# Turning the last probability tile of each head group without TensorE

**Trace summary.** One profiled execution on the slowest core, in us unless ns is written; L12 is line 12 of the kernel. 1 busy time (PEld: TensorE's weight loads), 2 busy tenths in 40 slices (PEclk: granted clock), 3 DMA queues, 4 the chain that ended last, 5 costly groups with the idle time before them and its releaser, 6 DMA issues.

```text
span 1015.9 us, 13424 instructions
## 1 busy us (share of the span) xinstructions
PE 1007.2 (99%) x5127; PEld 835.9 (82%) x5127; DVE 638.2 (63%) x853; ACT 481.0 (47%) x825; POOL 115.9 (11%) x172
## 2 busy tenths in 40 slices
PE   9999999999999999999999999999999999999997
PEld 8888788878878887888888888998888888888886
DVE  6798898889879888542322333776666666632114
ACT  6668757755865778232211232644344344331121
POOL 6023003300410320000000030200000000000001
PEclk9999999999999999999999999999999999999999
DMA  6433541435344232423233426233243343232312
GB/s 205 142 119 131 167 118 54 155 125 145 95 166 125 94 130 79 135 83 124 83 110 97 165 83 190 60 84 83 83 121 85 83 122 84 83 125 85 123 42 83
DMA packets 119226, 113.36 MB, mean 112 GB/s; under 512 B 13999, under 2 KB 108811, under 8 KB 119179
## 3 DMA queue, kind: packets, MB, share of 16 engines
q1 hardware_dynamic: 119179, 112.72, 35.5%
HBM read 109.94 MB, written 2.77 MB: 111 GB/s over the span
## 4 chain that ended last, share of the span: by engine, by line
PE 89%; DVE 4%; ACT 3%; POOL 1%; DMA 1%; issue 1%; SPq 1%; DVEq 0%; POOLq 0%; ACTq 0%
PE ps L1476 21%; PE ps L1478 20%; PE ps L1477 20%; PE ps L1485 5%; PE ps L1483 5%; PE ps L1484 5%; PE ps L1604 3%; PE ps L1675 2%; PE ps L1676 2%; PE ps L1677 2%; PE ps L1800 2%; DVE conv L1105 1%; PE ps L1811 1%; DVE wlo L974 1%; PE ps L1640 1%
## 5 line engine op out<-in xcount | busy, mean ns | idle before, releaser
L974 DVE TENSOR_TENSOR wlo<-raw,whi 128x2048 fp32r<-128x2048 f32 (+2 forms) x82 | 184.0, 2245 | 200.4 <-ACT whi L535 200.0
L1476 PE MATMUL ps<-uhi,whi 128*128 128x512 f32 x768 | 301.3, 392 | 0.0
L1478 PE MATMUL ps<-uhi,wlo 128*128 128x512 f32 x768 | 299.0, 389 | 0.0
L1477 PE MATMUL ps<-ulo,whi 128*128 128x512 f32 x768 | 298.9, 389 | 0.0
L535 ACT ACTIVATE whi<-raw 128x2048 fp32r<-128x2048 f32 (+2 forms) x82 | 153.8, 1877 | 167.1 <-PE ps L1485 93.0
L1478 PEld LDWEIGHTS ps<-uhi,wlo 128*128 128x128 f32 x768 | 144.2, 188 | 30.3
L1476 PEld LDWEIGHTS ps<-uhi,whi 128*128 128x128 f32 x768 | 144.2, 188 | 30.1 <-issue 0.8
L1477 PEld LDWEIGHTS ps<-ulo,whi 128*128 128x128 f32 x768 | 144.3, 188 | 29.1
L1405 DVE SCALAR_TENSOR_TENSOR yT<-ps,fpar,yT 128x511 f32<-128x511 f32 x88 | 65.7, 749 | 36.6 <-ACT yT L931 35.0
L931 ACT ACTIVATE yT<-ps,fpar 128x512 f32<-128x512 f32 x44 | 34.1, 780 | 97.8 <-DVE fpar L1400 68.0
L1476 PE MATMUL ps<-rhi,whi 128*128 128x512 f32 x192 | 74.8, 390 | 0.0
(11 more groups left out here) (270 smaller groups left out, 1432.5 us busy)
## 6 DMA issues: line engine op xcount, KB each, us to landing
raw<-in_w_in_dram SPq DMA_DIRECT2D x24, 1024.0 KB
raw<-in_w_up_dram SPq DMA_DIRECT2D x44, 512.0 KB
raw<-in_w_down_dram SPq DMA_DIRECT2D x11, 1024.0 KB
sums_bc<-sum_rows_scratch SPq DMA_DIRECT2D x16, 512.0 KB, 3.9
raw<-in_w_ssd_out_dram SPq DMA_DIRECT2D x8, 1024.0 KB
raw<-in_w_in_dram SPq DMA_DIRECT2D x15, 512.0 KB
grow_bc<-sum_rows_scratch SPq DMA_DIRECT2D x12, 512.0 KB, 5.8
raw<-in_w_attn_out_dram SPq DMA_DIRECT2D x4, 1024.0 KB
```

The costliest lines, as they stand in the source:

```text
L974: dve.tensor_tensor(wlo[sl][:, 0:width] if into is None else into, raw[sl][:, 0:width], h.bitcast(F32), ALU.subtract).then_inc(s["lo_done" ...
L1476: pe.matmul(bank(b)[:, span], hi_[:, k, c], ah[:, span], start=first and k == ks[0], stop=False)
L1477: pe.matmul(bank(b)[:, span], hi_[:, k, c], al[:, span], start=False, stop=False)
L1478: ins = pe.matmul(bank(b)[:, span], lo_[:, k, c], ah[:, span], start=False, stop=last and k == ks[-1])
```

**Timings so far.**

- median of 3 runs: 1018.18 us (1018.18 to 1018.77)
- profiled execution, its time: 1017.64 us
- profiled execution, its span: 1015.9 us
- TensorE matmul busy: 1007.2 us, 99% of the span
- VectorE busy: 638.2 us, 63%
- ScalarE busy: 481.0 us, 47%
- GpSimd busy: 115.9 us, 11%
- granted TensorE clock: 0.998

**Computes.**

```python
scores = einsum('bcqgrd,bckgd->bcgrqk', qc, kb) * (1.0 / sqrt(HEAD_DIM))
probs = softmax(concatenate([where(valid, scores, -inf), sink], -1), -1)[..., :-1]
out = einsum('bcgrqk,bckgd->bcqgrd', probs, vb)
...
merged = sigmoid(g_a) * (out @ w_attn_out) + sigmoid(g_b) * (ssd @ w_ssd_out)
h = h + rmsnorm(merged @ w_out)
h = h + rmsnorm(ffn(h))
```

**Patch.** For t = 3 of every group, `turn_p` and the copy out of PSUM are gone. VectorE turns `probs` by 32 x 32 blocks into `xdtd` (free at that time) right after `divide`; the 16 blocks of each head are then put in their places in `pT` by 16 copies of 32 partitions x 4 x 32, eight on ScalarE and eight on GpSimd. `weigh_values` waits for all 16. Tiles 0 to 2 are turned as before.

```diff
+        def p_move(i, j):
+            of = xdtd[32 * i:32 * i + 32, :].rearrange("p (h j r) -> p h j r", h=QH, j=4)[:, :, j, :]
+            return pT[32 * j:32 * j + 32, :, 32 * i:32 * i + 32], of
+        P_MOVES = tuple((i, j) for i in range(4) for j in range(4))
+        P_ACT = 8
+        def p_turned(G, t):
+            return G * (NT - 1) + t
...
 GpSimd, at the end of a group:
+                pool.wait_ge(s["grown"], (G + 1) * (NT - 1))
+                pool.wait_ge(s["p_blocks"], G + 1)
+                pool.wait_ge(s["o_mm"], (G + 1) * NT - 1)
+                for i, j in P_MOVES[P_ACT:]:
+                    to, of = p_move(i, j)
+                    pool.tensor_copy(to, of).then_inc(s["p_moved"], 1)
...
 ScalarE, tile t:
                     if t == NT - 1:
                         hi_next(7, 4 * QKV if G < NG - 1 else BLK)
+                        act.wait_ge(s["p_blocks"], G + 1)
+                        act.wait_ge(s["o_mm"], T)
+                        for i, j in P_MOVES[0:P_ACT]:
+                            to, of = p_move(i, j)
+                            act.activation(to, of, ACT.Copy).then_inc(s["p_moved"], 1)
                         if G == NG - 1:
                             for k in O_ORDER[0:5]:
                                 split_o(k)
...
-                    act.wait_ge(s["pT_mm"], T + 1)
-                    act.activation(pT[:, :, :].rearrange("p h l -> p (h l)"), bank(4), ACT.Copy).then_inc(s["pT_sb"], 1)
                     if t < NT - 1:
+                        act.wait_ge(s["pT_mm"], p_turned(G, t) + 1)
+                        act.activation(pT[:, :, :].rearrange("p h l -> p (h l)"), bank(4), ACT.Copy).then_inc(s["pT_sb"], 1)
...
 VectorE, tile t:
                     divide()
+                    if t == NT - 1:
+                        dve.wait_ge(s["st_mm"], (G + 1) * (NT - 1))
+                        dve.wait_ge(s["p_ok"], T + 1)
+                        dve.transpose(xdtd[:, :], two(probs[:, :, :])).then_inc(s["p_blocks"], 1)
...
 TensorE, weigh_values:
-                pe.wait_ge(s["pT_sb"], T + 1)
+                if t < NT - 1:
+                    pe.wait_ge(s["pT_sb"], p_turned(G, t) + 1)
+                else:
+                    pe.wait_ge(s["p_moved"], len(P_MOVES) * (G + 1))
...
 TensorE, start of a group, and gate_a of the last one:
                     half_features(0, 1)
-                    turn_p(G - 1, NT - 1)
                     pe.wait_ge(s["y_done"], G * NT - 1)
...
                     diagonal(NG - 1, NT - 1)
-                    turn_p(NG - 1, NT - 1)
                 features(1, 0, 1, u).then_inc(s["blk_done"], 1)
```

More of the change, by code:

```diff
@@ L173, in hybrid_block @@
             "rows_ok", "rows_out", "sums_in", "grow_in", "fell", "lexp", "grown", "skip_ok", "cb_mm", "cbm_ok", "s_mm", "smx", "sexp", "p_ok", "z_mm", "ztanh", "zg_ok",
-            "m_ok", "pT_mm", "pT_sb", "off_mm", "scaled", "y_mm", "y_done", "xdt_ok", "xdtd_ok", "st_mm", "st_ok", "gated", "squared", "sq_ok",
+            "m_ok", "pT_mm", "pT_sb", "p_blocks", "p_moved", "off_mm", "scaled", "y_mm", "y_done", "xdt_ok", "xdtd_ok", "st_mm", "st_ok", "gated", "squared", "sq_ok",
             "norm_mm", "mean_ok", "means_out", "means_in", "root_ok", "roots_out", "roots_in", "yn_ok", "o_mm", "o_sb",
@@ L756, in softmax_exp @@
                         act.wait_ge(s["smx"], T + 1)
-                        act.wait_ge(s["pT_mm"], T)
+                        if t:
+                            act.wait_ge(s["pT_mm"], p_turned(G, t))
+                        else:
+                            act.wait_ge(s["p_blocks"], G)
                         for h in range(QH):
@@ L1709, in conv_tiles @@
                         if f == 0:
-                            pe.wait_ge(s["pT_sb"], G * NT)
-                        elif f == 1:
                             pe.wait_ge(s["sexp"], G * NT * (QH + 1))
@@ L1718, in conv_tiles @@
                             pe.wait_ge(s["tab_sb"], 2)
-                        else:
+                        elif f > 3:
                             pe.wait_ge(s["conv_ok"], G * 6 + (f - 3))
@@ L1793, in group @@
                     if t:
-                        pe.wait_ge(s["pT_sb"], T)
+                        pe.wait_ge(s["pT_sb"], p_turned(G, t))
                         pe.wait_ge(s["sexp"], T * (QH + 1))
```

**Outcome.** Change in run time: +0.22%.

The change made the kernel slower: 1020.01 us against 1017.93 us, medians of 20 runs each, ratio 1.0022 with a 95% interval from 1.0016 to 1.0028. That is 2.1 us more; 1.6 us less had been forecast (1016.6 against 1018.18 us).

A forecast was written before the change was run, and what follows sets the result against it. TensorE was taken to bound the kernel: its removed transposes save 1.8 us, while the added transpose and copies should finish before the product and cost no wait. Forecast 1016.6 us, 8 times in 10 between 1015.4 and 1019.0.

The forecast's parts named there:

- sixteen transposes less: On TensorE's queue, four transposes fewer at the end of each of four groups: 0.44 us per group, 1.8 us saved.
- TensorE would come to the product near 117.0 us: End of group 0: TensorE reaches the product needing the turned block at 117.35 - 0.36, about 117.0 us.
- VectorE's block transpose: After the divide, VectorE turns the block ready at 111.70 in about 0.70 us, done by about 112.4 us.
- the weights' rests: VectorE's rest of the next weights moves about 0.5 us, ending about 114.2 us, before first use near 118.
- ScalarE's eight copies: Block copies after VectorE's transpose: 0.3 us each, 2.4 us, beside GpSimd's and done before the product.
- GpSimd's eight: Block copies beside ScalarE's: 0.3 to 0.5 us each, 2.4 to 4.0 us, done before the product with little room.
- The prediction's strongest rival: GpSimd's eight copies take 686 ns each, 5.5 us; TensorE waits about 0.9 us at four products; 1020.5 us; no separate chance.
- the 4.6 us: Group 0: time from the turned block at about 112.4 us to the product at about 117.0, left for the copies.

**Why the prediction was wrong.**

The forecast was 1.6 us faster; the kernel became 2.1 us slower. Step by step:

- **TensorE is the bound, and sixteen transposes less are worth 1.8 us.** Right, as far as the spread of the runs can tell. With the last tile's turn left out altogether the kernel took 1016.33 us against 1017.66, 1.3 us less, and its profiled span was 1.7 us shorter (1014.2 against 1015.9 us); 1.8 us had been read from the start times in TensorE's timeline. TensorE would come to the product near 117.0 us, the prediction said; it was ready at 117.38 in a trace that ran 0.42 us late there. (For that arrival the prediction took 0.36 us off and for the saving 0.44 us a group; the difference decides nothing.)
- **VectorE's block transpose fits, about 0.70 us.** Right: 0.71 us, and the weights' rests still came in time.
- **ScalarE's eight copies take about 0.3 us each, 2.4 us.** Right: 0.31 us each, 2.64 us for the eight with the steps between them.
- **GpSimd's eight take 0.3 to 0.5 us each, 2.4 to 4.0 us, and end before the product.** This is the step that failed: the copies were priced as if VectorE's work beside them cost them nothing. They took 5.51 us and ended at 118.57 us, 1.2 us after TensorE was ready for the product. TensorE waited 1.25 us in each of three groups and 0.32 us in the last, 4.1 us in all. The wait less the saving, 4.1 - 1.7 = 2.4 us, accounts for the 2.1 us of the medians and the 2.6 us between the two profiled spans, as closely as runs of one kernel agree (1017.22 to 1018.94 us before the change).
- **The prediction's strongest rival: a copy's cost on GpSimd is mostly fixed, the eight take 8 x 686 ns, 5.5 us, and the time is 1020.5 us.** The size came out right by luck; the mechanism was wrong. By itself a copy takes 0.29 us, just under the low end of the estimate of 0.3 to 0.5 us. When VectorE was made to stand still in the first three groups until the copies were done, the same eight took 2.71 us, the wait in those groups was gone and the kernel took 1016.64 us.

**The main cause:** GpSimd's copies are held up while VectorE runs operations with two operands in SBUF, and the last of the copies then makes TensorE wait 4.1 us for its operand. A copy that took 0.29 us beside an idle VectorE took 1.67 us beside a 1.72 us subtraction of that kind, 0.64 us beside multiplications of 0.69 to 0.78 us, and 0.29 us beside an addition that reads one operand from PSUM. Making VectorE stand still shows that its work was the cause. That it takes two operands in SBUF is read from such pairs in the traces; no run changed where an operand lies. With three of GpSimd's eight copies moved to ScalarE, whose copies kept their 0.31 us throughout, the kernel took 1016.17 us: the whole of the saving and none of the wait.

The Trainium skill has this in its page "SBUF — State Buffer", section "Who interferes with whom": a VectorE instruction with two SBUF inputs contends with a GpSimd instruction that reads SBUF, since the second input comes in over the read interface that the two share. This case's traces agree, with 0.29 us beside one SBUF operand and 0.64 to 2.20 us beside two.

The profile before had the evidence. Its group of GpSimd copies of 32 x 512 gave a mean of 686 ns, and the prediction scaled that by size. But single copies of that group (line 477) differ with what VectorE does beside them:

```profile
70.00 2.28 DVE L1105 SCALAR_TENSOR_TENSOR conv<-ps,par,conv 128x511 f32<-128x511 f32 x3
72.19 2.11 DVE L1114 SCALAR_TENSOR_TENSOR conv<-tanh_c,conv 128x512 f32<-128x512 f32 x2
...
L477 POOL COPY x_tok<-zg x1: 607/607/607, 70.1 to 70.1; 32x512 f32<-32x512 f32 x1
...
L477 POOL COPY x_tok<-zg x1: 957/957/957, 72.8 to 72.8; 32x512 f32<-32x512 f32 x1
...
L477 POOL COPY x_tok<-zg x1: 607/607/607, 74.8 to 74.8; 32x512 f32<-32x512 f32 x1
```

At 70.1 us VectorE read one operand from PSUM (line 1105), at 72.8 us it multiplied two operands from SBUF (line 1114), and at 74.8 us it stood still. Of the forty copies, eight took 950 to 1064 ns, and all eight began while line 1114 ran; the other 32 took 604 to 617 ns. What needed asking was not what a copy costs on average, but what VectorE would be doing in the 4.6 us in which these eight had to finish. The timeline before shows it: a subtraction of two SBUF operands, an addition with one operand from PSUM, and then four multiplications of two SBUF operands.

```profile
111.97 1.76 DVE L974 TENSOR_TENSOR wlo<-raw,whi 128x1536 fp32r<-128x1536 f32 x1 [0.27 <-ACT whi L535]
113.65 0.68 DVE L1269 TENSOR_TENSOR yT<-ps,conv 128x512 f32<-128x512 f32 x1
114.44 2.50 DVE L1076 TENSOR_TENSOR yT<-yT,zg 128x512 f32<-128x512 f32 x4
```

**What to carry to other kernels.**

Before work is put on GpSimd with a deadline, list what VectorE runs in that window. Where it read two operands from SBUF here, GpSimd's copies moved at VectorE's pace, and the mean from another stage did not tell it. Where an engine waits for several helpers, balance them by their durations in that window and not by their number: here TensorE waited for the slower helper with eight copies each on ScalarE and GpSimd, and did not with eleven and five. And when a saving on the bounding engine is 0.4 us a time, 1.25 us of lateness in one helper is enough to turn it round, so the room in front of the consumer has to be worked out with the slowest helper's worst duration.

**What had not been expected of the hardware.**

- The hold-up was unequal here. Beside GpSimd's copies VectorE's four multiplications went from 2.50 to 2.78 us in all, 0.07 us each, and its subtraction did not get longer (1.72 against 1.76 us), while the eight copies took twice as long. A small copy that began 0.2 us behind the subtraction lasted about as long as it: 1.67 us beside 1.72 us, 2.20 us beside 2.25 us in the last group.
- GpSimd's copies of 32 partitions were cheap by themselves, 0.29 us for 128 elements a partition against ScalarE's 0.31 us; what made the engine late was what VectorE did beside it.
- The hold-up goes the other way too. In the kernel before, a copy of 32 x 512 began at 72.13 us, 0.06 us ahead of a VectorE operation on two SBUF operands. The copy kept its 0.61 us, and the VectorE operation took 1.10 us, against 0.68 us for the same operation at 68.6 us. In these pairs the instruction that began second was the one held.

```profile
L477 POOL COPY x_tok<-zg x1: 606/606/606, 72.1 to 72.1; 32x512 f32<-32x512 f32 x1
...
L1114 DVE SCALAR_TENSOR_TENSOR conv<-tanh_c,conv x1: 1096/1096/1096, 72.2 to 72.2; 128x512 f32<-128x512 f32 x1
...
L1114 DVE SCALAR_TENSOR_TENSOR conv<-tanh_c,conv x1: 680/680/680, 68.6 to 68.6; 128x512 f32<-128x512 f32 x1
```
